# Projecting the decay and beta gates straight into token rows, instead of as rows of gates that are transposed

## The edit

The gates' product is turned round. For each of the eight chunks, the chunk's 128 tokens of `h` (128 x 128, for each of the eight `kt`) are now the weight, and the 32 gate columns are moved through it; the result has tokens on the partitions at once. The transposes, ScalarE's two copies and `abT` go. The result lies in bank 4 instead of bank 3, the gates' task has 14 steps instead of 12 over the same share of the plan entry, and the other engines' parts move with it. Nothing else is touched.

```diff
--- before.py
+++ after.py
@@ -417,7 +417,6 @@
         oc = [A(o + 1024 * i, 1024) for i in range(2)]
         o += 2048
         fjunk = A(o, 1024)
-        abT = fjunk[0:32, :]
         o += 1024
         gcT = A(o, 128)
         ssq, ssk, sso, nk = [[A(o + 256 + 16 * j + 8 * i, 8) for i in range(2)] for j in range(4)]
@@ -448,9 +447,9 @@
         unit_v = flow("unit_v", [(h, n) for h in heads for n in ("eps", "set")])
         unit_pow = flow("unit_pow", heads)
         z_th, z_out = flow("z_th", heads), flow("z_out", heads)
-        gate_mm = flow("gate_mm", [("abT", 0), ("abT", 1), "ab", "cum", "rows"])
+        gate_mm = flow("gate_mm", ["ab", "cum", "rows"])
         gate_v = flow("gate_v", ["raw", "g", "beta", "gc", "dec", "set"])
-        gate_a = flow("gate_a", [("abT", 0), ("abT", 1), "abs", "rate", "ln", "beta", "egl", "egc", "rows"])
+        gate_a = flow("gate_a", ["abs", "rate", "ln", "beta", "egl", "egc", "rows"])
         rows_out = flow("rows_out", range(8), 16)
 
         hp = [(h, part) for h in heads for part in range(2)]
@@ -482,7 +481,7 @@
 
 
         NPREP, NINV, NSCAN, NFIN = 16, 22, 3, 4
-        plan = [merged((("prep", 0), 2 * NPREP, 0.0, 1.0), (("gates",), 12, 0.0, 0.9), (("bias",), 13, 0.3, 1.0))]
+        plan = [merged((("prep", 0), 2 * NPREP, 0.0, 1.0), (("gates",), 14, 0.0, 0.9), (("bias",), 13, 0.3, 1.0))]
         for s in range(16):
             h, part = divmod(s, 2)
             threads = [(("inv", h, part), NINV, 0.0, 1.0)]
@@ -554,20 +553,13 @@
         def pe_gates(t):
             t.wait_ge(turned_lo, ("x", 7, 1))
             t.wait_ge(u_lo, "wab")
-            pg, pc = bank(3), bank(5)
-            for hf in range(2):
+            pg, pc = bank(4), bank(5)
+            for i in range(8):
                 for kt in range(8):
-                    o = mm3(t, bank(4 + hf)[0:32, :], [w_[:, kt, :] for w_ in wab_part], [h_[:, kt, 512 * hf:512 * hf + 512] for h_ in (h_hi, h_lo)], kt == 0, kt == 7)
-                    if kt == 7:
-                        o.then_inc(*gate_mm.tick(("abT", hf)))
-                    if kt % 4 == 3:
-                        yield
-            yield
-            t.wait_ge(gate_a, ("abT", 1))
-            for i in range(8):
-                o = t.do.transpose(pg[:, 32 * i:32 * i + 32], abT[:, 128 * CH[i]:128 * CH[i] + 128], ident[0:32, 0:32])
-            o.then_inc(*gate_mm.tick("ab"))
-            yield
+                    o = mm3(t, pg[:, 32 * i:32 * i + 32], [h_[:, kt, 128 * CH[i]:128 * CH[i] + 128] for h_ in (h_hi, h_lo)], [w_[:, kt, :] for w_ in wab_part], kt == 0, kt == 7)
+                if i == 7:
+                    o.then_inc(*gate_mm.tick("ab"))
+                yield
             yield
             yield
             t.wait_ge(gate_v, "g")
@@ -777,14 +769,9 @@
 
         def act_gates(a):
             tm, ga, be = gt["egc"], gt["g"], gt["beta"]
-            pgv = bank(3)[:, 0:256].rearrange("p (c n) -> p c n", c=8)
+            pgv = bank(4)[:, 0:256].rearrange("p (c n) -> p c n", c=8)
             pc = bank(5)
-            yield from idle(4)
-            for hf in range(2):
-                a.wait_ge(gate_mm, ("abT", hf))
-                a.do.activation(abT[:, 512 * hf:512 * hf + 512], bank(4 + hf)[0:32, :], ACT.Copy).then_inc(*gate_a.tick(("abT", hf)))
-            yield
-            yield
+            yield from idle(8)
             a.wait_ge(gate_v, "raw")
             a.do.activation(tm, ga, ACT.Abs).then_inc(*gate_a.tick("abs"))
             a.wait_ge(gate_a, "abs")
@@ -1036,13 +1023,13 @@
 
         def dve_gates(v):
             ga, tm, be = gt["g"], gt["egc"], gt["beta"]
-            pgv = bank(3)[:, 0:256].rearrange("p (c n) -> p c n", c=8)
+            pgv = bank(4)[:, 0:256].rearrange("p (c n) -> p c n", c=8)
             pc = bank(5)
 
             def gate_rows(off):
                 return dtb[:, off:off + 16].rearrange("p (a n) -> p a n", a=1).to_broadcast([P, 8, 16])
 
-            yield from idle(6)
+            yield from idle(8)
             v.wait_ge(gate_mm, "ab")
             v.do.tensor_tensor(ga, pgv[:, :, 0:16], gate_rows(0), ALU.add).then_inc(*gate_v.tick("raw"))
             v.wait_ge(gate_v, "raw")
@@ -1326,7 +1313,7 @@
 
 
         def sp_gates(sp):
-            yield from idle(11)
+            yield from idle(13)
             sp.wait_ge(gate_a, "rows")
             for i in range(8):
                 sp.do.dma_start(sc_g[:, i // 4, 128 * (i % 4):128 * (i % 4) + 128], gcT[16 * i:16 * i + 16, :]).then_inc(*rows_out.tick(i))
```

## What the kernel has to compute

```python
h = _rmsnorm(x, ln_mix_pre[l])                        # x: (1, 1024, 1024) f32
proj = jnp.einsum('bsd,dc->bsc', h, w_in[l]).astype(f32)
...                                                   # q, k, v: conv over 5 tokens, silu; q and k to unit norm
g_f = _gdn_decay(proj[..., C_AF:C_AB], a_log_f[l], dt_bias_f[l])    # 8 columns each
g_b = _gdn_decay(proj[..., C_AB:C_BF], a_log_b[l], dt_bias_b[l])
beta_f = jax.nn.sigmoid(proj[..., C_BF:C_BB])
beta_b = jax.nn.sigmoid(proj[..., C_BB:C_QB])
o_a = (_chunk_gated_delta(qa, ka, va, g_f, beta_f)
       + flip(_chunk_gated_delta(flip(qa), flip(ka), flip(va), flip(g_b), flip(beta_b))))
...                                                   # dilated attention, merge, MLP, second block

def _gdn_decay(a, a_log, dt_bias):
    return -jnp.exp(a_log.astype(jnp.float32)) * jax.nn.softplus(a + dt_bias.astype(jnp.float32))
```

## Baseline

| | before |
|---|---|
| median of three runs | 3446.97 us (3445.08 to 3449.26) |
| time of the profiled execution | 3445.08 us, its span 3443.3 us |
| TensorE matmul (PE) busy | 3180.9 us, 92% |
| weight loads (PEld) busy | 2589.5 us, 75% |
| VectorE (DVE) busy | 1519.4 us, 44% |
| ScalarE (ACT) busy | 1054.8 us, 31% |
| GpSimd (POOL) busy | 387.1 us, 11% |
| mean granted TensorE clock | 0.964 |

### Its profile

How to read it: one execution, slowest core, us unless ns; L and a number is a source line. 1 busy time by engine, 2 the same in 40 slices (tenths; PEclk the granted TensorE clock), 3 DMA queues, 4 the chain that set the end, 5 groups by cost and what they waited for, 6 DMA issues and landing times.

```text
span 3443.3 us, 38843 instructions
## 1 busy us (share of the span) xinstructions
PE 3180.9 (92%) x16203; PEld 2589.5 (75%) x16203; DVE 1519.4 (44%) x2112; ACT 1054.8 (31%) x2290; POOL 387.1 (11%) x441
## 2 busy tenths in 40 slices
PE   6989989988989998989989999999999999998997
PEld 4677877877778777777854588888888877777886
DVE  5455555556554223121114335444444467532452
ACT  3443343343343223222320033112221234213452
POOL 2122222222232000000001000000000011001111
PEclk9999999999999999998999999999999999997998
DMA  2211111110011110101251402111111220111010
GB/s 106 71 46 47 38 43 40 41 37 25 26 34 43 59 55 32 48 33 53 83 211 59 180 37 90 49 49 49 49 47 45 87 101 25 62 37 43 26 38 25
DMA packets 59455, 195.38 MB, mean 57 GB/s; under 512 B 7664, under 2 KB 15344, under 8 KB 49552
## 3 DMA queue, kind: packets, MB, share of 16 engines
q1 hardware_dynamic: 58272, 191.29, 16.1%
q10 hardware_dynamic: 1008, 1.61, 0.1%
HBM read 158.89 MB, written 33.98 MB: 56 GB/s over the span
## 4 chain that ended last, share of the span: by engine, by line
PE 76%; DVE 10%; ACT 8%; issue 3%; DMA 1%; POOL 1%; SPq 0%; ACTq 0%; DVEq 0%; POOLq 0%
PE ps L2282 17%; PE ps L2284 17%; PE ps L2283 17%; PE ps L1982 4%; PE ps L2159 3%; PE ps L692 2%; DVE ar L1086 2%; PE ps L686 2%; PE ps L1652 2%; PE ps L3160 2%; PE ps L1617 1%; PE ps L729 1%; PE ps L3117 1%; PE ps L698 1%; ACT r L285 1%
## 5 line engine op out<-in xcount | busy, mean ns | idle before, releaser
L2282 PE MATMUL ps<-r,r 128*128 128x512 f32 (+2 forms) x2656 | 1058.9, 399 | 25.5 <-DVE ar L2811 4.0
L2284 PE MATMUL ps<-r,r 128*128 128x512 f32 (+2 forms) x2656 | 1007.1, 379 | 0.0
L2283 PE MATMUL ps<-r,r 128*128 128x512 f32 (+2 forms) x2656 | 1006.7, 379 | 0.0
L2282 PEld LDWEIGHTS ps<-r,r 128*128 128x128 f32 x2656 | 516.3, 194 | 119.2 <-issue 18.6
L2284 PEld LDWEIGHTS ps<-r,r 128*128 128x128 f32 x2656 | 513.6, 193 | 95.9
L2283 PEld LDWEIGHTS ps<-r,r 128*128 128x128 f32 x2656 | 516.3, 194 | 82.4 <-issue 5.1
L2282 PE MATMUL ps<-r 128*128 128x512 f32 x512 | 199.8, 390 | 0.8 <-DVE r L2275 0.8
L2284 PE MATMUL ps<-r 128*128 128x512 f32 x512 | 199.3, 389 | 0.0
L2283 PE MATMUL ps<-r 128*128 128x512 f32 x512 | 199.3, 389 | 0.0
L2532 DVE TENSOR_TENSOR ar<-ar,ps 128x512 f32<-128x512 f32 x224 | 151.1, 686 | 92.1 <-PE ps L2284 92.0
L2270 ACT ACTIVATE r<-ar 128x2048 fp32r<-128x2048 f32 x48 | 91.7, 1910 | 260.8 <-PE ps L2284 254.4
(11 more groups left out here) (319 smaller groups left out, 4367.3 us busy)
## 6 DMA issues: line engine op xcount, KB each, us to landing
ar<-wst SPq DMA_DIRECT2D x75, 1024.0 KB, 4.8
t<-wst SPq DMA_DIRECT2D x52, 512.0 KB, 4.0
ar<-x SPq DMA_DIRECT2D x16, 512.0 KB, 9.8
ar<-sc_g SPq DMA_DIRECT2D x32, 256.0 KB, 4.8
sc_h<-ar SPq DMA_DIRECT2D x32, 256.0 KB, 2.1
sc_x<-ar SPq DMA_DIRECT2D x16, 512.0 KB, 2.9
ar<-sc_x SPq DMA_DIRECT2D x16, 512.0 KB, 4.1
sc_b<-ar SPq DMA_DIRECT2D x24, 260.0 KB, 2.0
```

The costliest lines, as they stand in the source:

```text
L2282: t.do.matmul(o, l[0], r[0], start=first, stop=False)
L2283: t.do.matmul(o, l[0], r[1], start=False, stop=False)
L2284: return t.do.matmul(o, l[1], r[0], start=False, stop=last)
```

## Measured

Slower: a run takes 0.64% more time than it did.

The changed kernel took 3470.8 us (median of four, 3458.82 to 3474.27) against 3446.09 us before: a ratio of 1.0064, 95% interval 1.0039 to 1.0089. The prediction was 3455 us with a range to 3462: the direction was right, and the time lies above the range. The profiled execution of the changed kernel took 3462.98 us, its span 3461.2 us.

A forecast was written before the change was run, and what follows sets the result against it. TensorE's stream was taken as the bound around the change: +7.0 us at k's eviction and some 1.2 us from the eighth group, in sum +8 us, giving 3455 us, range 3449.5 to 3462.

The forecast's parts named there:

- TensorE bounds this stretch: Projections, gate products and bias matmuls run on TensorE without a gap until ScalarE evicts k's second half at 80.43 us.
- the pace of 16-column ones: Gates' product: 192 matmuls start 0.11 us apart, read as the pace of weight changes at full clock; about 21.3 us.
- costs TensorE 9.7 us more: TensorE's sum: about 21.3 us added, against 11.0 us of old matmuls and eight transposes of 0.61 us removed.
- about 8 us of this reach the end: Seven groups delay k's eviction by 7.0 us; of the eighth, behind it among small holes, some 1.2 us remain.
- the moved order of the gates on ScalarE and VectorE: The longer plan moves the gates' chain into k's convolution instead of ahead of it; counted as zero.
- the one on the clock: Narrow gate groups: a lower granted clock expected at most in part, wide projections standing between; a few us, upper range only.
- The way out that the prediction priced at 3449 us: Before 133 us, k's convolution and decay rows lose a wait and TensorE's holes soak up the rest; no separate chance.
- The eviction of k's second half: End of k on ScalarE: seven of the eight gate groups stand ahead of it, against all old work; +7.0 us.

## Looking back

### Why the direction was right and the time too short

**What the prediction got right.** It said that TensorE bounds this stretch, that 192 matmuls with 32 columns take the pace of 16-column ones, 0.11 us, that the product's new form therefore costs TensorE 9.7 us more, and that about 8 us of this reach the end. The trace shows 0.11 us from start to start. In a kernel that differs from the changed one only in that each of the 192 matmuls moves 256 columns instead of 32, the clock stayed up, and the first inversion started 9.8 us later than before the change. 1.7 us of that are the dearer 256 columns, which leaves 8.1 us for the product. That the moved order of the gates on ScalarE and VectorE costs nothing by itself held as well: with the old product and the gates' steps at the new places the kernel took 3443.62 us, a ratio of 0.999 to the kernel before.

**The step that failed** was the one on the clock. The prediction saw a fall of the clock in a run of 16-column matmuls in the old trace, and put it into the range as "a few us", with the reason that wide projections stand between the groups; its range left 7 us above the forecast. The wide projections did not prevent the fall, and its cost measured 13.0 us by the medians. In the changed kernel the granted clock was 0.80, 0.78, 0.92 and 0.91 in four stretches from 42 to 112 us for which the profile of the kernel before had 1.00, with TensorE busy in all of them without a hole. Behind each of the first five groups of narrow matmuls in the first profile, the clock went to its low level no later than about 0.8 us after the wide ones began. The wide ones paid, with 0.43 us from start to start instead of 0.23. The prediction had looked for the cost in the narrow matmuls themselves, which at first ran at full pace. The old trace already had it the other way, behind the very run of 16-column matmuls that the prediction read:

```profile
...
2802.63 0.36 PE L2284 MATMUL ps<-r,r 128*128 128x16 f32 x1
2802.84 0.77 PE L2282 MATMUL ps<-r,r 128*128 128x512 f32 x1
2803.42 0.63 PE L2283 MATMUL ps<-r,r 128*128 128x512 f32 x1
2803.84 0.63 PE L2284 MATMUL ps<-r,r 128*128 128x512 f32 x1
...
2808.11 0.63 PE L2282 MATMUL ps<-r,r 128*128 128x512 f32 x1
...
```

The narrow matmuls end there, and the wide ones go on at 0.43 us apart, a granted clock of 0.50, until 2808.5 us.

**The main cause of the measured outcome** is therefore this: turning the product round fills TensorE's stream with matmuls of 32 columns, one each 0.11 us, and the clock falls behind them. Of the three kernels timed side by side, the one before took 3448.49 us, the one with 256 moving columns 3458.82 and the changed one 3470.09. So of 21.6 us, 8.6 are the product (10.3 less the 1.7 for the dearer columns), and 13.0 are the clock (11.3 and the same 1.7), if the clock stays up in all executions with 256 columns as it did in the profiled one: 256 instead of 32 moving columns, with more work for TensorE, made the whole kernel 11.3 us faster and kept the clock at 1.00 in the profile.

Single profiles give other shares, since each is one execution. In the first profile of the changed kernel the first inversion came 18.5 us later, 8.1 of it the product and 10.4 the clock (152.1 us against 143.4 with 256 columns, and the 1.7). In a second one, of an execution 7.2 us longer, the delay was 28.0 us and the clock took 19.9. That is more than the 13.0, since the profile with 256 columns fell on an execution 4.7 us below its median, and since the longer execution took 2 us less than that one behind the first inversion. The profiles also start the stretch differently: the gates' first matmul starts at 45.74 us before, 45.19 with 256 columns and 44.74 in the first profile of the changed kernel, so these shares are good to about 1 us.

The clock's cost can be read off the windows. Each stretch loses its length times one minus its clock: 16 x 0.20 + 18 x (0.22 + 0.08 + 0.09 + 0.09) = 11.8 us from 42 to 130 us in the first profile, and 16 x 0.19 + 18 x (0.22 + 0.41 + 0.41 + 0.04) = 22.5 us in the longer one. The Trainium skill's page "TensorE: Matmul & The Clock Gate" (section Terms) puts the penalty in the same way, as throttled time times one minus the clock's ratio. The two sums lie 1.4 and 2.6 us above the 10.4 and 19.9 us that arrived at the first inversion.

**Nothing was given back later.** From the first inversion to the end of the span the kernels need 3309.7 us (before), 3309.1 (changed), 3308.8 (256 columns), 3309.5 (old product, new order) and 3306.8 (the longer execution of the changed kernel). The way out that the prediction priced at 3449 us, holes of TensorE before 133 us that soak the work up, did not come: of the 9.7 us that the product adds to TensorE, 8.1 arrived. The eviction of k's second half alone came 14.0 us later in the first profile of the changed kernel, and 8.0 us later with 256 columns (1.5 of it the dearer columns), where the prediction had 7.0.

**What stays open.** Why the clock stays low for longer in some executions of the same program, from 76 us on, no run tells, nor why it stayed up behind two of the eight groups. The kernel before varies as much (3439.81 to 3455.59 us, with a mean clock of 0.965 to 0.961), and where in its span was not profiled. Whether the clock also stays up in the longer executions with 256 columns was not profiled either. What mixture of narrow and wide matmuls would keep it up was not tried.

### What to carry to other kernels

Turning a thin product round, so that the large operand becomes the weight, removes a transpose but needs a new 128x128 weight for each few columns: count start distances, here 48 at 0.23 us against 192 at 0.11 us. And where a fall of the clock shows behind narrow matmuls anywhere in the old trace, price it in the sum, on the wide matmuls that follow, and not only in the range. The windows view with the granted clock tells such a cost from waits: TensorE is busy throughout (18.00 of 18.00 us), and the clock is below 1 (0.78). The start distances confirm it: 0.43 us instead of 0.23.

### What the runs showed of the hardware

- A TensorE that the profile shows as busy throughout can still lose its clock: 16.00 of 16.00 us busy, and a granted clock of 0.80. The busy share does not show it. The Trainium skill's page "TensorE: Matmul & The Clock Gate" (section "HAM oscillation — how this bites in real kernels") tells of a clock that falls while TensorE waits for data between groups of matmuls; here it fell without such a wait, and came back while wide matmuls ran without a pause (0.43 us apart up to 51.46 us, then 0.11 in the next narrow group).
- More work per matmul made the kernel faster, by 11.3 us. With a 128x128 weight each, matmuls of 256 moving columns start 0.12 us apart and those of 32 columns 0.11, but only the wide ones kept the clock at 1.00 in the profile.
- Executions of one program differed by 15 us (3458.82 to 3474.27 us) along their mean clock, 3.1 us for each 0.001 of it. Those of the kernel before differed as much (3439.81 to 3455.59 us), so one execution of each is not enough to compare two such kernels.
